# State transposes, weight split and first rows of the compression placed inside the scan of a decoder step

## The diff under test

In the scan: DVE takes the copies of the B rows from ACT; each of units 3 to 10 carries one eighth of the high part of the compression weights on ACT, and each of units 4 to 11 the rest on DVE; the state transposes follow unit 16 and the convolution rows units 17 and 18, in two halves, with ACT copying each in units 17, 18 and 19. The weights, the constants and the rows of the prompt are loaded when the scan starts. The last x_to_end product of POOL, which nothing reads, goes. Behind the scan: 4 filler matmuls where 24 were; the bias rows are made after the first half chunk, and stored with one store ahead of the sixth sequence where four stores stood ahead of the fourth. Buffers get other addresses, so that what is now filled early shares no memory with the scan.

```diff
@@ SyncE, at the start of the scan
+            for a in range(2):
+                sp.dma_start(w1p[:, a], ...).then_inc(ld_w1, 16)
...
+            sp.wait_ge(kv_stored, 64)
+            for p in range(4):
+                for q in range(2):
+                    prompt_rows(p, q)
             sp.wait_ge(tok_evac, 25)
...
@@ SyncE, behind the scan
-            sp.wait_ge(fin_copied, 2)
...
+            sp.wait_ge(fin_copied, 1)
             sp.dma_start(dram(O["ssm_prompt"], 0, ...), hso[:]).then_inc(ssd_stored, 16)
+            sp.wait_ge(fin_copied, 3)
...
             sp.wait_ge(phase, 12)
-            sp.dma_start(oh[:], A["onehot"]).then_inc(ld_c, 16)
...
-            sp.wait_ge(ssd_stored, 48)
             for k, s in enumerate(CORD):
-                if k == 3:
+                if k == 0:
+                    continue
+                if k == 2:
+                    sp.wait_ge(ssd_stored, 80)
+                    sp.dma_start(oh[:], A["onehot"]).then_inc(ld_c, 16)
+                if k == 5:
                     sp.wait_ge(rb_ready, 1)
-                    for h in range(0, NH, 4):
-                        sp.dma_start(dram(rb, 16 * rb_row(h) * BL, [[32 * BL, 4], [BL, 16], [1, BL]]),
-                                     brow[h:h + 4, :].unsqueeze(1).broadcast_to([4, 16, BL])).then_inc(rb_stored, 16)
+                    sp.dma_start(rb, brow[:].unsqueeze(1).broadcast_to([NH, 16, BL])).then_inc(rb_stored, 16)
@@ ACT, in the scan
+                if 3 <= w < 11:
+                    a, j = (w - 3) // 4, 4 * ((w - 3) % 4)
+                    act.activation(w1h[:, a, j:j + 4], w1p[:, a, j:j + 4], ACT.Copy).then_inc(prep_hi, 1)
+                if w == 17:
+                    act.wait_ge(sT_ready, 3)
+                    act.activation(hso[:].rearrange("p (a s) n -> p a (s n)", a=2), ps[:, 6:8, :], ACT.Copy).then_inc(fin_copied, 1)
+                if w >= 18:
...
+                    act.activation(cso[w - 18][:].rearrange("p (b c) -> p b c", b=2), ps[0:27, 6:8, :], ACT.Copy).then_inc(fin_copied, 1)
@@ DVE, ahead of the scan's units and in them
+            for t, (t0, n) in enumerate(TILES):
+                dve.wait_ge(tokT_ready, 3 * t + 3)
+                dve.tensor_copy(Bk[0:n, t, :], ps[0:n, (3 * t + 2) % 6, :]).then_inc(cm_ready, 1)
...
+                if 4 <= w < 12:
+                    a, j = (w - 4) // 4, 4 * ((w - 4) % 4)
+                    dve.wait_ge(prep_hi, w - 3)
+                    dve.tensor_tensor(w1l[:, a, j:j + 4], w1p[:, a, j:j + 4], w1h[:, a, j:j + 4].bitcast(F32), ALU.subtract).then_inc(w1_lo_done, 1)
-            dve.wait_ge(few_T, 5)
             dve.wait_ge(ss2_ready, 20)
-            dve.tensor_copy(cso[:].rearrange("p (b c) -> p b c", b=4), ps[0:27, 0:4, :]).then_inc(fin_copied, 1)
-            dve.tensor_copy(hso[:].rearrange("p (a s) n -> p a (s n)", a=2), ps[:, 4:6, :]).then_inc(fin_copied, 1)
@@ TensorE, in the scan and behind it
+                if w == 16:
+                    pe.wait_ge(unit_done, 16)
+                    for k in range(8):
+                        i = pe.transpose(ps[:, 6 + k // 4, ...], hst[:, 128 * k:128 * k + 128], ident)
+                    i.then_inc(sT_ready, 1)
+                if 17 <= w < 19:
+                    pe.wait_ge(fin_copied, w - 16)
+                    for k in range(8):
+                        i = pe.transpose(ps[0:27, 6 + k // 4, ...], cst[:, 8 * (w - 17) + k, :], ident)
+                    i.then_inc(sT_ready if w == 17 else few_T, 1)
             join(pe, 2)
-            keep_busy(6, 8)
...
-            keep_busy(6, 4)
-            pe.wait_ge(rb_ready, 1)
+            keep_busy(6, 2)
+            pe.wait_ge(ld_c, 160)
...
             for x in range(CX):
                 hidden(x)
                 if x:
                     second(x - 1)
+                if x == 0:
+                    bias_rows()
```

More of the change, by code:

```diff
@@ L208, in build @@
         cmk = at("C_by_sequence", [128, 2, NB, 32], SS + 28672)
[L209 to L213, removed]
+        hst = at("h_state", [128, 1024], RA + 45056)
+        seg = at("seg", [128, 2, 4, 128], RA + 49152)
+        yoff = at("y_off", [64, 1024], RA + 53248)
+        xdt = at("x_dt", [128, 2, 1024], RA + 57344)
+        xte = at("x_to_end", [128, 2, 1024], RA + 65536)
         sp_ = at("ssd_small", [128, 512], RX + 5376)
@@ L220, in build @@
         pool_ch = sem("pool_chain")
-        decw = at("decay_weights", [128, 2, 4, 128], RA + 31744)
-        scm = at("masked_scores", [128, 2, 128], RA + 35840)
+        decw = at("decay_weights", [128, 2, 4, 128], RA + 30720)
+        scm = at("masked_scores", [128, 2, 128], RA + 34816)
         dec = sp_[:, 448:512].rearrange("p (k s) -> p k s", k=8)
         ngb = at("norm_gain", [128, 1024], RX + 1280)
-        tmp2 = at("y_tmp", [128, 256], RA + 71680)
-        sqj3 = at("squares_unused3", [128, 256], RA + 30720)
+        tmp2 = at("y_tmp", [128, 256], RA + 35840)
+        sqj3 = at("squares_unused3", [128, 256], RB + 34816)
         vw = at("softplus_terms", [128, 160], RX + 1280)
@@ L229, in build @@
         yos = zs[64:128, 4, :]
-        cso = at("conv_out", [27, XBC], RA + 30720)
-        hso = at("state_out", [128, 8, 128], RA + 47104)
+        cso = [at("conv_out0", [27, 1024], RA + 57344), at("conv_out1", [27, 1024], RA + 65536)]
+        hso = at("state_out", [128, 8, 128], RA + 69632)
         ld_ssd = sem("ld_ssd")
@@ L247, in build @@
         h0T_ready, h0T_evac, sT_ready, xte_s_ready = sem("h0T_ready"), sem("h0T_evac"), sem("s_rows_ready"), sem("x_to_end_s_ready")
-        decT_ready, cm_ready, dec_ready, newps_ready, new_ready = sem("decay_sums_ready"), sem("C_by_sequence_ready"), sem("dec_ready"), sem("newps_ready"), sem("new_ready")
+        decT_ready, cm_ready, dec_ready, newps_ready, new_ready = sem("decay_sums_ready"), sem("C_by_sequence_then_B_rows"), sem("dec_ready"), sem("newps_ready"), sem("new_ready")
         bexp_ready, xt_ready = sem("bexp_ready"), sem("xt_ready")
@@ L267, in build @@
         gact = at("cmp_hidden", [128, 2, 256], RA + 69632)
-        cs = at("cmp_small", [128, 480], RA + 71680)
+        cs = at("cmp_small", [128, 464], RC + 3456)
         w2t, b1t, b2k, hb = cs[:, 0:128].rearrange("p (a d) -> p a d", a=2), cs[:, 128:130], cs[:, 130:131], cs[:, 132:134]
@@ L271, in build @@
         tab = cs[0:33, 360:376]
-        oh = at("onehot_sb", [33, BL], RA + 18432)
+        oh = at("onehot_sb", [33, BL], XF + 11520)
         brow = at("bias_rows", [NH, BL], RX + 5376)
@@ L520, in _, with prompt_rows @@
             sp.dma_start(ngb[:], dram(A["ssm_norm_g"], 0, [[0, 128], [1, 1024]])).then_inc(ld_ssd, 16)
+            for a in range(2):
+                sp.dma_start(w1p[:, a], dram(A["cmp_w1"], a * 262144, [[128, 128], [16384, 16], [1, 128]])).then_inc(ld_w1, 16)
+            for o in (0, 4, 8, 12):
+                sp.dma_start(tab[0:32, rb_row(o):rb_row(o) + 7:2], A["rel_table"][:, o:o + 4], allow_slow_non_contiguous=True).then_inc(ld_c, 16)
+            sp.dma_start(pes, A["cmp_pe"].rearrange("l a (s q) d -> (l a s) (q d)", q=2)).then_inc(ld_c, 16)
+            sp.dma_start(w2t, dram(A["cmp_w2"], 0, [[64, 128], [8192, 2], [1, 64]])).then_inc(ld_c, 16)
+            sp.dma_start(b1t, dram(A["cmp_b1"], 0, [[1, 128], [128, 2]]), allow_slow_non_contiguous=True).then_inc(ld_c, 16)
+            for a in range(2):
+                sp.dma_start(cs[64 * a:64 * a + 64, 130:131], dram(A["cmp_b2"], 0, [[1, 64], [1, 1]])).then_inc(ld_c, 16)
+            sp.dma_start(b2v, dram(A["cmp_b2"], 64, [[0, NCMP], [1, 64]])).then_inc(ld_c, 16)
+            sp.wait_ge(kv_stored, 64)
+            def prompt_rows(p, q):
+                src = O["kv_prompt"].rearrange("l b t s g d -> (l b t) (s g) d")[128 * p:128 * p + 128].rearrange("(i q) x d -> i x q d", q=2)[:, 0:8]
+                sp.dma_start(craw[64 * (p % 2):64 * (p % 2) + 64, 0, p // 2][:, :, q, :], src[:, :, q, :]).then_inc(slot_loaded[0], 16)
+            for p in range(4):
+                for q in range(2):
+                    prompt_rows(p, q)
             sp.wait_ge(tok_evac, 25)
@@ L530, in _ @@
                              kvt[8 * q:8 * q + 8, 4, 1024:1536]).then_inc(out_stored, 16)
-            for a in range(2):
-                sp.dma_start(w1p[:, a], dram(A["cmp_w1"], a * 262144, [[128, 128], [16384, 16], [1, 128]])).then_inc(ld_w1, 16)
-            sp.wait_ge(fin_copied, 2)
-            sp.dma_start(O["ssm_conv_prompt"].rearrange("l b k c -> (l b k) c"), cso[0:3, :]).then_inc(ssd_stored, 16)
-            sp.dma_start(O["ssm_conv_sample"].rearrange("l b k c -> (l b k) c"), cso[3:27, :]).then_inc(ssd_stored, 16)
+            sp.wait_ge(fin_copied, 1)
@@ L536, in _ @@
             sp.dma_start(dram(O["ssm_prompt"], 0, [[STATE, 128], [16384, 8], [1, STATE]]), hso[:]).then_inc(ssd_stored, 16)
+            sp.wait_ge(fin_copied, 3)
+            for j in range(2):
```

(88 more changed lines are left out.)

## The computation

```python
def ssd_scan(x, a, bm, cm, h0):          # chunks of 128 tokens
    def step(h, inp):
        xc, ac, bc, cc = inp
        acum = jnp.cumsum(ac, axis=1)
        ...
        y = jnp.einsum('bign,bjgn->bijg', cc, bc) ...   # masked, with decay, times xc
        y = y + jnp.einsum('bign,bgrpn->bigrp', cc, h) * jnp.exp(acum)[..., None]
        h = h * jnp.exp(acum[:, -1])[..., None, None] + jnp.einsum('bjgn,bjgrp->bgrpn', bc, xc * to_end[..., None])
        return h, y

def compress(rows, pe, w1, b1, w2, b2, n_blk):
    ch = rows[:, :(n_blk + 1) * CMP_STRIDE].reshape(b, n_blk + 1, CMP_STRIDE, g, d)
    hid = (jnp.einsum('bnsgd,sdh->bngh', ch[:, :-1] + pe2[0], w12[0])
           + jnp.einsum('bnsgd,sdh->bngh', ch[:, 1:] + pe2[1], w12[1]) + b1)
    return jnp.einsum('bngh,hd->bngd', jax.nn.gelu(hid), w2) + b2
```

## Where the time went without the edit

| what | before |
|---|---|
| median of 3 runs | 3093.53 us (3082.89 to 3093.74) |
| profiled execution: time, span | 3088.88 us, 3087.1 us |
| mean granted TensorE clock | 0.986 |
| busy PE / DVE / ACT / POOL | 96% / 36% / 33% / 36% |
| 640 to 751 us (scan): PE busy, granted clock | 93.16 us, 0.88 |
| 751 to 770 us: PE busy, granted clock | 15.45 us, 0.82 |
| 770 to 817 us: PE busy, granted clock | 32.85 us, 0.89 |
| 817 to 874 us (compression): PE busy, granted clock | 56.72 us, 1.00 |

### Profiler output for the unedited kernel

How to read it: one execution, slowest core, us unless ns; L and a number is a source line. 1 busy time by engine, 2 the same in 40 slices (tenths; PEclk the granted TensorE clock), 3 DMA queues, 4 the chain that set the end, 5 groups by cost and what they waited for, 6 DMA issues and landing times.

```text
span 3087.1 us, 57712 instructions
## 1 busy us (share of the span) xinstructions
PE 2969.0 (96%) x22382; PEld 2781.3 (90%) x22382; DVE 1106.0 (36%) x1940; ACT 1013.9 (33%) x1983; POOL 1124.0 (36%) x911
## 2 busy tenths in 40 slices
PE   8999999988887989998999999999999999999998
PEld 7999977776765669988999999999999999999998
DVE  3144320017335763135222222222222233434444
ACT  4122322244235773235222222222222223434433
POOL 2444323343001224445444444444444444444443
PEclk9999999998999999999999999999999999999999
DMA  7333343331537004433222222222222222222234
GB/s 194 82 82 82 85 128 92 90 96 31 114 135 158 2 22 148 138 110 101 82 82 82 82 83 82 82 82 82 82 82 82 83 81 83 81 83 81 81 111 142
DMA packets 385851, 285.39 MB, mean 92 GB/s; under 512 B 95603, under 2 KB 322003, under 8 KB 384396
## 3 DMA queue, kind: packets, MB, share of 16 engines
q1 hardware_dynamic: 383620, 279.04, 31.5%
q10 hardware_dynamic: 2112, 4.72, 0.4%
HBM read 259.98 MB, written 31.97 MB: 95 GB/s over the span
## 4 chain that ended last, share of the span: by engine, by line
PE 87%; ACT 4%; issue 3%; DVE 3%; SPq 2%; POOL 1%; DMA 0%; DVEq 0%; POOLq 0%; ACTq 0%; PEldq 0%
PE ps L2396 17%; PE ps L1794 15%; PE ps L1796 15%; PE ps L1795 15%; PE ps L2294 7%; PE ps L1854 3%; PE ps L1855 3%; PE ps L1856 3%; SPq L576 1%; PE ps L2261 1%; ACT scores_p L984 1%; PE ps L2227 1%; ACT pT_prompt L995 1%; PE ps L2240 1%; PE ps L2152 1%
## 5 line engine op out<-in xcount | busy, mean ns | idle before, releaser
L1736 POOL TENSOR_TENSOR w_lo<-w_raw,w_hi 128x512 fp32r<-128x512 f32 x572 | 740.6, 1295 | 1107.5 <-ACT w_hi L1093 626.6
L1794 PE MATMUL ps<-hT_hi,w_hi 128*128 128x288 f32 x3520 | 1048.0, 298 | 1.0 <-DVE hT_lo L1156 0.6
L1795 PE MATMUL ps<-hT_lo,w_hi 128*128 128x288 f32 x3520 | 1040.7, 296 | 0.0
L1796 PE MATMUL ps<-hT_hi,w_lo 128*128 128x288 f32 x3520 | 1037.2, 295 | 0.0
L1796 PEld LDWEIGHTS ps<-hT_hi,w_lo 128*128 128x128 f32 x3520 | 665.2, 189 | 0.0
L1794 PEld LDWEIGHTS ps<-hT_hi,w_hi 128*128 128x128 f32 x3520 | 661.4, 188 | 3.0 <-DVE hT_lo L1156 0.8
L1795 PEld LDWEIGHTS ps<-hT_lo,w_hi 128*128 128x128 f32 x3520 | 662.8, 188 | 0.0
L1093 ACT ACTIVATE w_hi<-w_raw 128x512 fp32r<-128x512 f32 x328 | 208.3, 635 | 814.0 <-PE ps L1796 814.0
L1668 POOL TENSOR_TENSOR w_lo<-w_raw,w_hi 128x512 fp32r<-128x512 f32 x176 | 233.0, 1324 | 415.1 <-ACT w_hi L772 415.1
L772 ACT ACTIVATE w_hi<-w_raw 128x512 fp32r<-128x512 f32 x258 | 162.9, 631 | 610.6 <-PE ps L1796 229.6
L755 DVE TENSOR_TENSOR act_lo<-ffn_act_T,act_hi 128x576 fp32r<-128x576 f32 x172 | 219.2, 1275 | 319.0 <-ACT act_hi L748 318.8
(11 more groups left out here) (384 smaller groups left out, 3591.7 us busy)
## 6 DMA issues: line engine op xcount, KB each, us to landing
w_raw<-in_ffn_w_gate SPq DMA_DIRECT2D x172, 256.0 KB, 2.8
w_raw<-in_ffn_w_up SPq DMA_DIRECT2D x172, 256.0 KB, 2.8
w_raw<-in_ffn_w_down SPq DMA_DIRECT2D x172, 256.0 KB, 3.0
w_raw<-in_w_in SPq DMA_DIRECT2D x144, 256.0 KB, 2.7
w_raw<-in_w_out SPq DMA_DIRECT2D x64, 256.0 KB, 3.3
w_raw<-in_w_in SPq DMA_DIRECT2D x64, 128.0 KB, 2.7
cmp_rows<-in_cache_kv SPq DMA_DIRECT2D x64, 128.0 KB, 3.1
kv_rows<-in_cache_kv SPq DMA_DIRECT2D x32, 256.0 KB
```

The lines of the kernel that those rows point to most:

```text
L1736: pool.tensor_tensor(w_lo[:, u % 2, :], w_raw[:, u % 4, :], w_hi[:, u % 2, :].bitcast(F32), ALU.subtract).then_inc(lo_done, 1)
L1794: pe.matmul(o, W[0], X[0], start=(k == 0), stop=False)
L1795: pe.matmul(o, W[0], X[1], start=False, stop=False)
L1796: i = pe.matmul(o, W[1], X[0], start=False, stop=(k == KT - 1))
```

## Measured

Run time went down by 0.75%.

| what | before | after |
|---|---|---|
| median of 6 runs | 3088.64 us (3082.89 to 3093.74) | 3065.48 us (3059.19 to 3074.46) |
| ratio to before | | 0.9925, 95% interval 0.9912 to 0.9937 |
| profiled execution: time, span | 3088.88 us, 3087.1 us | 3062.52 us, 3060.7 us |
| mean granted TensorE clock | 0.986 | 0.987 |

The kernel is 23.2 us faster. The first fence has the windows of the kernel before, cut where its stages end: scan, from the join to the first compression matmul, the early and the late part of the compression, the two attention stages. The second has the same stages of the kernel after. Columns: stretch in us, its length, busy time and count of each engine, granted clock, DMA share, GB/s.

The account below looks back on a forecast made before the run. TensorE binds the kernel overall, but from scan end to mid-compression it waits, runs filler, then waits for rows. About 12 us earlier start plus 12 to 14 of row waits, less some 4: about 21 us, so 3072 us, range 3060 to 3088.

Parts of the forecast that it names:

- 12 to 14 us of row waits gone with some 4 given back: Compression: 12 to 14 us of row waits gained; the bias store's new place and issuing 64 row loads may take back some 4.
- The scan would end near 755 us, as before: Scan, paced by DVE at about 3.1 us a unit: despite added work it ends near 755, where its tail ended before.
- 4.5 us for the weight split on DVE: Scan: splitting the compression weights adds 4.5 us to DVE, in eight pieces.
- some 4 for transposes and ACT copies in the last units: Scan's last units: transposes and ACT copies moved in from behind it may lengthen them by some 4 us.
- The 2.5 us that moving the copies of the B rows to DVE should give back: Start of the scan: B rows of the first copies go from ACT to DVE, giving back about 2.5 us.
- The first compression matmul would come 12 us earlier: Behind the scan: tail moved inside, fewer fillers, early rows and constants bring the first matmul near 761 instead of 773.4.
- The row wait would go because the bias stores move from ahead of the fourth sequence to ahead of the sixth: Compression: moving the four bias stores, 7.5 us of issue, should end TensorE's 10.5 us wait for the fourth sequence.
- The way to the other side: POOL and ACT collisions lengthen the scan 15 us, the queue stalls the seventh and eighth sequence; nothing gained, about 3097 us.

## Looking back

### Why the prediction was right, and where its reason was not

It forecast 3072 us, from a scan of unchanged length, a compression that starts about 12 us earlier, and 12 to 14 us of row waits gone with some 4 given back. Measured were 3065.48 us against 3088.64, 23.2 us of gain against 21. (The 3072 were counted from 3093.5 us, the median of the first three runs of the kernel before; most of the distance to 3065.48 is that.)

**The scan would end near 755 us, as before: it did** (join at 755.93 against 755.74 us), but its terms are shown only in part. Foreseen were 4.5 us for the weight split on DVE and some 4 for transposes and ACT copies in the last units. From the first to the last output matmul of the scan, the four kernels here with the old scan took 67.3 to 68.9 us, the three with the changed one 72.5 to 75.8, which is 3.6 to 8.5 us more where the two terms together make 8.5. They cannot be parted: with the split taken out again these matmuls took 72.6 us, as much as the fastest execution that has it. The split's eight pieces held DVE for 7.2 us, for one took 2.38 us and the others 0.68 or 0.69. The 2.5 us that moving the copies of the B rows to DVE should give back are not seen: the first output matmul came at 677.7 instead of 677.9 us. What stood behind the last unit shrank from 8.9 us (746.8 to 755.7) to 2.6.

**The first compression matmul would come 12 us earlier: 9.9 us** (763.54 against 773.42 us). The 4 fillers that were kept took 3.78 us at a granted clock of 0.65 in that stretch, part of it at the lower of the clock's two levels (1.2 GHz); eight took 3.70 us at 1.00 in the kernel before. The reason was the right one, and it has two halves that are worth little alone: with 4 fillers in the kernel before, nothing was gained (ratio 1.0006, interval 0.9994 to 1.0019), for TensorE then waited for constants and prompt rows; with 24 fillers put back into the changed kernel, 9.7 us were lost.

**The row wait would go because the bias stores move from ahead of the fourth sequence to ahead of the sixth: this step failed.** The waits for rows went, all 11.8 us of them, but not by the move. The four stores moved alone in the kernel before left the time as it was (0.9996, interval 0.9985 to 1.0007): the wait came back at the later rows, 7.8 us of it. One store in their place, unmoved, made the kernel before faster by 11.7 us (0.9962, interval 0.9948 to 0.9976). Four stores put back into the changed kernel at the new place made it 14.1 us slower, with 10.4 us of waits. The change also merges the four stores into one, and that is what took the waits away; the prediction has no term for it. It had read the trace: four stores with 7.5 us of issue and a slow queue behind them. It took the slow queue as something that happens where the stores stand, and did not ask why it was slow. With four rows to a store the DMA engines were 0.29 busy and moved 51 GB/s; with 16 rows in one store they were 0.93 busy and moved 135 GB/s. With the four stores 3.8 of the stores' packets were under way at a time, with the one store 15, each for 0.39 us. That also is why nothing was given back, where 4 us were foreseen: after the change TensorE waits for no row in the compression. So the number came near in part by luck: the start brought 2 us less than foreseen, the rows some 3 to 5 more (12.7 us from first to last matmul against 8 to 10), and they brought it by a step that was not in the sum.

The Trainium skill, page "DMA: Bandwidth & Descriptors", section "Rules for kernel authors", says that an outermost dimension smaller than 16 confines a DMA to at most that many of the 16 engines. The trace agrees: with 4 rows to a store 3.8 packets were under way on the mean, and 0.29 is near four of sixteen; which engines they were on no record here shows.

The main cause of the measured gain is thus two things of about the same size: 11.7 us for one bias store in place of four, and about 10 us for a compression that starts 7.6 us after the join instead of 17.7, because constants and first rows are there and the fillers are not. Their sum, 21 to 22 us, is near the 23.2 measured. The way to the other side, a scan longer by 15 us with a stall at the seventh and eighth sequence, did not come: from the first to the last output matmul the scan grew by 6.7 us, most of which its shorter tail gave back (6.3 us), and no row was waited for. Slow DVE instructions of the kind that it feared stand in both kernels (an h_state product of 0.41 us takes 1.78 at the same place in both); the inserted pieces added one of 2.38 us.

### What to carry to other kernels

When a queue is slow behind a transfer, look at the DMA share and the GB/s of that stretch first: a low share while the queue is full, as the 0.29 here, says that few of its packets move at a time, and then its shape is to be changed, as moving it only moves the wait. Filler work in a wait is free until the wait is gone; take both out together, and price each with the other in place and without it. A gain read from a wait must name what made it, for two parts of a change can both pass as its cause; here only moving the stores without merging them, and merging them without moving them, told the two apart.

### What the runs showed of the hardware

A large store holds up the row loads behind it on its queue for about as long as its packets move, and fewer packets at a time make that longer. A row load takes 0.60 us of issue. Behind the one store, put in the place of the four, the first five loads took 8.3 us together, one of them 4.75, and the store's last packet ended 8.2 us after its issue began. Behind the four stores the first five loads took 13.5 us together, the longest 3.90, and the stores' last packet ended 21.6 us after the first store's issue began. The issue times of the row loads in the kernel before, and in that with one store (least, median and most, in ns):

```profile
L576 SPq DMA_DIRECT2D cmp_rows<-in_cache_kv x64: 598/598/3900, 767.9 to 848.5; - x64
L574 SPq DMA_DIRECT2D cmp_rows<-in_cache_kv x64: 598/598/4753, 767.6 to 836.5; - x64
```

TensorE's clock can stay at its lower level (1.2 GHz) with the engine busy all the time: the kernel with the split behind the scan shows a granted clock of 0.50 from 763 to 790 us and matmuls of 160 columns in 0.41 us, where the changed kernel ran them in 0.28 us at 1.00. Ahead of it both had a scan tail at 0.50 and a stretch of some 8 us with fillers, and at the end of that stretch TensorE waited for DVE, 2.15 us with the split behind the scan and 0.85 us in the changed kernel. What made the difference stays open.
